# The new keys' scores of the sample attention, computed at the end of the prompt attention

### Which function is being tuned?

```python
def latent_attention(q_lat, q_rope, c, kr, q_pos, k_pos):
    s = (jnp.einsum('bqhr,bkr->bhqk', q_lat, c)
         + jnp.einsum('bqhp,bkp->bhqk', q_rope, kr)).astype(jnp.float32) * ATTN_SCALE
    s = jnp.where(k_pos[None, :] <= q_pos[:, None], s, -jnp.inf)
    pr = jax.nn.softmax(s, axis=-1).astype(c.dtype)
    return jnp.einsum('bhqk,bkr->bqhr', pr, c)
...
        c_all = jnp.concatenate([c_past.astype(c_new.dtype), c_new], axis=1)
        kr_all = jnp.concatenate([kr_past.astype(kr_new.dtype), kr_new], axis=1)
```

### What was edited?

The scores of the new keys are computed in the prompt attention, on TensorE in the iteration after the last step's scores (i = 32), into a free bank. VectorE adds the mask as its last instruction of that stage and writes the sums to a buffer of 64 x 64 numbers that both stages see. The sample attention keeps the maximum and what follows.

```diff
@@ stage_prompt_attention, TensorE, in the loop over i
                     if i + 5 < n_steps:
                         prep(*step(i + 5))
+                    if i == n_steps:
+                        pe.wait_ge(prep_out, 4 * HEADS)
+                        for b in range(NSEQ):
+                            at, o = slice(SEQ + TS * b, SEQ + TS * (b + 1)), banks[0:HEADS * TS, 6, TS * b:TS * (b + 1)]
+                            for r in range(2):
+                                pe.matmul(o, sb.qlS[:, r, b].rearrange("p h t -> p (h t)"), sb.cT[:, r, at], start=(r == 0), stop=False)
+                            mm = pe.matmul(o, sb.qrS[0:ROPE, b].rearrange("p h t -> p (h t)"), sb.krT[:, at], start=False, stop=True)
+                        mm.then_inc(fresh_ready, 1)
@@ stage_prompt_attention, VectorE, after its loop
+                dve.wait_ge(fresh_ready, 1)
+                NQ = HEADS * TS
+                dve.tensor_tensor(sb.fresh[:], banks[0:NQ, 6, 0:NS].rearrange("p (b t) -> p b t", b=NSEQ),
+                                  K[0:NQ, K_NEW + NS - TS:K_NEW + NS].unsqueeze(1).broadcast_to((NQ, NSEQ, TS)), ALU.add)
@@ stage_sample_attention
-        new = buf("new_scores", [NQ, NSEQ, TS])
+        new = sb.fresh
@@ stage_sample_attention, TensorE
-                def fresh():
-                    for b in range(NSEQ):
-                        at, o = slice(SEQ + TS * b, SEQ + TS * (b + 1)), banks[0:NQ, 7, TS * b:TS * (b + 1)]
-                        for r in range(2):
-                            pe.matmul(o, sb.qlS[:, r, b].rearrange("p h t -> p (h t)"), sb.cT[:, r, at], start=(r == 0), stop=False)
-                        mm = pe.matmul(o, sb.qrS[0:ROPE, b].rearrange("p h t -> p (h t)"), sb.krT[:, at], start=False, stop=True)
-                    mm.then_inc(fresh_ready, 1)
...
-                fresh()
                 for n in range(PAIRS + 1):
@@ stage_sample_attention, VectorE
                 dve.wait_ge(zeroed, 1)
-                dve.wait_ge(fresh_ready, 1)
-                dve.tensor_tensor(new[:], banks[0:NQ, 7, 0:NS].rearrange("p (b t) -> p b t", b=NSEQ),
-                                  K[0:NQ, K_NEW + NS - TS:K_NEW + NS].unsqueeze(1).broadcast_to((NQ, NSEQ, TS)), ALU.add).then_inc(fresh_put, 1)
+                dve.reduce_max(top_new[:], new[:], AX).then_inc(fresh_put, 1)
                 dve.wait_ge(fresh_put, 1)
-                dve.reduce_max(top_new[:], new[:], AX).then_inc(fresh_put, 1)
+                dve.tensor_scalar(neg[0:NQ, :, 0], top_new[:], -ATT_SCALE, None, ALU.mult).then_inc(fresh_put, 1)
                 dve.wait_ge(fresh_put, 2)
-                dve.tensor_scalar(neg[0:NQ, :, 0], top_new[:], -ATT_SCALE, None, ALU.mult).then_inc(fresh_put, 1)
-                dve.wait_ge(fresh_put, 3)
@@ program
+            sb.fresh = abuf("fresh", [HEADS * TS, NSEQ, TS])
```

More of the change, by code:

```diff
@@ L395, in stage_prompt_attention @@
         prep_ready, prep_out, prep_low = sem("prep_ready"), sem("prep_out"), sem("prep_low")
-        kr_high, kr_low = sem("kr_high"), sem("kr_low")
+        kr_high, kr_low, fresh_ready = sem("kr_high"), sem("kr_low"), sem("fresh_ready")
         scored, maxed, vec, expd, normed = sem("scored"), sem("maxed"), sem("vec2"), sem("expd"), sem("normed")
@@ L677, in stage_sample_attention @@
         p_ready, p_out = [sem("p_ready0"), sem("p_ready1")], [sem("p_out0"), sem("p_out1")]
-        zeroed, fresh_ready, fresh_put, fresh_expd, fresh_turned, fresh_out = (sem(n) for n in (
-            "zeroed3", "fresh_ready", "fresh_put", "fresh_expd", "fresh_turned", "fresh_out"))
+        zeroed, fresh_put, fresh_expd, fresh_turned, fresh_out = (sem(n) for n in (
+            "zeroed3", "fresh_put", "fresh_expd", "fresh_turned", "fresh_out"))
         maxed, negd, expd, alphad, pv_done, pv_out = (sem(n) for n in ("maxed", "negd", "expd", "alphad", "pv_done", "pv_out"))
```

### What does the profiler show before the change?

One profiled execution on the slowest core, in us unless ns is written; L12 is line 12 of the kernel. 1 busy time (PEld: TensorE's weight loads), 2 busy tenths in 40 slices (PEclk: granted clock), 3 DMA queues, 4 the chain that ended last, 5 costly groups with the idle time before them and its releaser, 6 DMA issues. The chain is left out here.

```text
span 2550.8 us, 38623 instructions
## 1 busy us (share of the span) xinstructions
PE 2367.5 (93%) x14519; PEld 1894.0 (74%) x14519; DVE 1846.6 (72%) x2273; ACT 1319.0 (52%) x1412; POOL 479.1 (19%) x413
## 2 busy tenths in 40 slices
PE   8898889989969898699888999999999999999997
PEld 4485657989945444399767788888888888888885
DVE  2575557237747676534557889999999999999998
ACT  1351114223325544431234777777777777777775
POOL 0002220000013233200116321122211222122214
PEclk9997998989979899799988999999999999999999
DMA  5105552312241443222626999999999999999995
GB/s 165 64 11 191 212 218 73 95 60 83 67 147 32 130 136 96 68 78 83 203 99 220 391 395 392 386 382 379 377 387 382 377 376 376 388 384 371 381 386 201
DMA packets 248483, 589.29 MB, mean 231 GB/s; under 512 B 28913, under 2 KB 120306, under 8 KB 243890
## 3 DMA queue, kind: packets, MB, share of 16 engines
q1 hardware_dynamic: 230826, 510.26, 54.0%
q0 software_dynamic: 17536, 77.36, 9.9%
HBM read 551.77 MB, written 35.80 MB: 230 GB/s over the span
## 5 line engine op out<-in xcount | busy, mean ns | idle before, releaser
L2581 DVE TENSOR_TENSOR w_lo<-w_raw,w_hi 128x2048 fp32r<-128x2048 f32 x291 | 660.2, 2290 | 53.9 <-ACT w_hi L2531 51.8
L2531 ACT ACTIVATE w_hi<-w_raw 128x2048 fp32r<-128x2048 f32 x288 | 550.1, 1916 | 129.6 <-PE banks L2459 103.9
L2459 PE MATMUL banks<-w_hi,x_hi 128*128 128x512 f32 x1024 | 319.9, 394 | 2.2 <-DVEq L2620 2.2
L2459 PE MATMUL banks<-w_lo,x_hi 128*128 128x512 f32 x1024 | 316.9, 391 | 0.0
L2459 PE MATMUL banks<-w_hi,x_lo 128*128 128x512 f32 x1024 | 316.3, 390 | 0.0
L2581 DVE TENSOR_TENSOR w_lo<-mergedT,w_hi 128x2048 fp32r<-128x2048 f32 x96 | 220.1, 2293 | 40.7 <-ACT w_hi L2531 40.7
L2459 PEld LDWEIGHTS banks<-w_hi,x_lo 128*128 128x128 f32 x1024 | 192.8, 188 | 41.0
L2459 PEld LDWEIGHTS banks<-w_lo,x_hi 128*128 128x128 f32 x1024 | 192.8, 188 | 40.8
L2459 PEld LDWEIGHTS banks<-w_hi,x_hi 128*128 128x128 f32 x1024 | 190.5, 189 | 40.2 <-DVEq L2620 2.3
L2407 POOL DMA_INDIRECT y_sum<-xT,to_row x31 | 51.0, 1644 | 830.6 <-ACT xT L2563 791.9
L2531 ACT ACTIVATE w_hi<-mergedT 128x2048 fp32r<-128x2048 f32 x96 | 183.8, 1915 | 33.8 <-PE banks L2459 30.5
(11 more groups left out here) (495 smaller groups left out, 4590.7 us busy)
## 6 DMA issues: line engine op xcount, KB each, us to landing
w_raw<-in_exp_w_gu SPq DMA_DIRECT2D x196, 1024.0 KB
w_raw<-in_exp_w_down SPq DMA_DIRECT2D x96, 1024.0 KB, 8.8
mergedT<-in_exp_w_gu SPq DMA_DIRECT2D x64, 1024.0 KB
mergedT<-in_exp_w_down SPq DMA_DIRECT2D x32, 1024.0 KB, 8.7
w_x<-in_w_in SPq DMA_DIRECT2D x11, 1024.0 KB
out<-h SPq DMA_DIRECT2D x20, 512.0 KB, 2.6
wz<-in_w_in SPq DMA_DIRECT2D x4, 2048.0 KB
dec<-acs_rows SPq DMA_DIRECT2D x16, 512.0 KB, 3.9
```

What stands on the lines that cost most here:

```text
L2459: mm = pe.matmul(banks[:, bank + c, :], x[:, k, :], part[:, s % NHI, j, c * 512:(c + 1) * 512], start=start, stop=last)
L2531: act.activation(w_hi[:, s % NHI], raw(s, par), ACT.Copy).then_inc(hi_ready, 1)
L2581: dve.tensor_tensor(w_lo[:, s % NHI], raw(s, par), w_hi[:, s % NHI].bitcast(F32), ALU.subtract).then_inc(lo_ready, 1)
```

### What were the times without the change?

| | us |
|---|---|
| median of 3 runs | 2549.55 |
| lowest, highest | 2544.48, 2557.62 |
| the profiled execution, time | 2552.52 |
| the profiled execution, span | 2550.8 |
| TensorE busy | 2367.5 (93%) |
| VectorE busy | 1846.6 (72%) |
| ScalarE busy | 1319.0 (52%) |

### Faster or slower?

New time over old: 1.0033, so close to no change.

The changed kernel took 2559.91 us (median of 23 runs, 2554.25 to 2568.48) against 2552.44 us for the kernel before (23 runs, 2544.48 to 2559.75). The ratio is 1.0033, with a 95% interval of 1.0023 to 1.0042, which is 8.4 us more (5.9 to 10.7 us); the two medians lie 7.5 us apart. It is within half a per cent, and clear of zero. Measured once more, in another series of runs, the ratio was 1.0046 (1.0030 to 1.0062), 11.7 us.

The account below looks back on a forecast made before the run. TensorE's program order was taken to bound the prompt attention's tail, and the query transfer the sample attention's start. The groups' 8 x 0.54 = 4.3 us, with nothing absorbed later, led to 2553.5 us, range 2546 to 2561 us.

Parts of the forecast that it names:

- Step 1: Start of the sample attention: removing the eight groups (5.97 us) frees TensorE, but the large products, waiting for queries, begin no earlier.
- Step 2: Tail of the prompt attention: the groups stand ahead of the last transposes, and all that follows on TensorE moves back by their length.
- Step 3: Prompt attention on TensorE: the shift is 8 x 0.54 = 4.3 us at full clock, at most the 5.97 us of before.
- Step 4: After the prompt stage: nothing later absorbs the +4.3 us, as stages follow one another.
- The gain named as possible: Start of the sample attention: TensorE, idle there, finds instructions or data earlier; up to 6 us return, giving 2548 us.
- The slowest case: Sample attention: idle start keeps half clock well into the second product; 5.97 us plus some 7 us give 2563 us.

### Why was the prediction right in its direction and its range, and off in one term?

The main cause of the 8.4 us is the eight groups of short products standing in TensorE's program order ahead of the last transposes of the prompt attention, where nothing hides them. All times here are counted from SyncE's first transfer of the queries to DRAM, ahead of the change: the sample attention began 6.86 us later than before. With the groups left out of both stages it began 0.08 us later, and the kernel took 0.9988 of the time before (0.9976 to 0.9999). At the end of the sample attention the changed kernel was 7.9 us later. "The second execution" below is a second profiled execution of the same changed kernel.

- Step 1, that taking the groups out of the sample attention frees nothing, since the first large product waits for the queries: this held. It started 5.59 us after the query fetch instead of 5.99, with 7.06 us of idle TensorE in front. Fetching the queries in the stage before let it start 2.48 us after the stage's start, and the first maximum over the scores came 3.3 us earlier in the stage. Computing the groups a second time at the old place left the kernel at 1.0032 of before (1.0015 to 1.0049), when the change alone had 1.0046 (1.0030 to 1.0062). One thing stays open: without the groups anywhere the kernel was 3.1 us faster than before (0.3 to 6.1 us), though at the end of the sample attention its trace was 0.4 us later.
- Step 2, that everything behind the groups moves back by their length: this held in kind. The last transposes began 5.19 us later, where the groups took 5.29 us, and 5.87 us later in the second execution. The probabilities for these transposes came just before: in the kernel before, the first weight load waited 0.20 us for them, and the groups could use 0.10 us of such time.
- Step 3, the size, +4.3 us at full clock: this term was mis-sized. It reckoned every group at the 0.54 us of the first two. The later groups are 0.84 us apart (199.09 to 199.93), as the granted clock fell to 0.50 among them; the eight took 5.29 us (5.96 us in the second execution). And the sum took the tail behind them at its old 3.02 us, while with the clock at half level for most of it, it took 4.56 us (4.95 us in the second execution). The delay of the transposes (5.19 and 5.87 us), the longer tail (1.54 and 1.93 us) and the mask's addition at the stage's end (0.13 and 0.12 us), which the sum put at nothing, make 6.86 and 7.92 us. With the groups behind the tail instead, the tail took 3.02 us again and the stage began 5.06 us later than before. The trace of before had shown the fall of the clock during these groups (granted clock 0.94 from 200 to 202 us, 0.50 from 202 to 204 us), and so the cost of whatever is put behind them could have been read from it. The prediction had named 5.97 us as the most that the groups could take, and left the tail at its old speed.
- Step 4, that nothing absorbs the shift: this held. At the last copy of the sample attention the change was 7.9 us later than before (9.2 us in the second execution), 1.07 us more than at the stage's start. That further 1.07 us is in no step. It may belong to TensorE's idle start: with the groups at the stage's start, in the kernel before and in the one that computes them in both places, the stretch from the first maximum to the last took 189.4 us, and in all five traces with an idle start 190.8 to 191.8 us. This was not settled.
- The gain named as possible, up to 6 us from instructions or data found earlier, did not come: the first large product started 0.40 us earlier after the fetch. The slowest case, 2563 us from an idle start that keeps the clock low, did not come in the main measurement either; with the products left out the idle start did not lengthen the first pair (its maximum came 21.70 us after the query fetch, against 22.95 us).
- The median of 2559.91 us is inside the range of 2546 to 2561 us, near its end, and 6.4 us above the forecast of 2553.5 us. Of these, 2.9 us lie in the kernel before, whose median was 2549.55 us over the three runs known then and 2552.44 us over 23. The forecast was also 0.35 us under its own sum (2549.55 + 4.3 = 2553.85 us). Counted as a ratio the loss was 8.4 us, twice the 4.3 us of the sum; the width of the range, and not the sum, took that in.

The Trainium skill, page "TensorE: Matmul & The Clock Gate", section "What's actually happening", says that "the default state is throttled, and activity releases the throttle". If activity is read as the profile's busy time, the traces here do not agree, and they decide: in the changed kernel TensorE was busy 4.00 us of 4.00 us with short products at a granted clock of 0.74, and 2.00 us of 2.00 us in the 2 us that followed, at 0.50.

### What carries over to other kernels?

Before work is moved off the start of a stage, look at what ends last there: work that runs under a transfer costs little or nothing where it is, and costs its full length where the engine has other work behind it. If it must move, the place that costs least is one where the engine waits: spread over four steps of the prompt attention the same products delayed the next stage by 3.15 us instead of 6.86. And products that in the trace are followed by a fall of the clock should not be priced by their first ones, nor put ahead of a chain that pays for the lower clock; when the transfer that ends last is the true limit, moving that is the change to try (2.48 instead of 5.59 us to the first large product). Here that did not make up for the groups' new place: with the queries fetched early as well, the kernel was still 5.9 us slower than before (2.6 to 9.4 us). The early fetch together with a cheaper place for the groups was not tried.

### What did the runs show of the hardware?

- The busy share did not tell what the clock does. From 202 to 204 us before, TensorE was busy 2.00 us of 2.00 with the 8-column products, at a granted clock of 0.50; spread in pairs between the products of four steps, the same groups left it at 1.00 from 184 to 202 us.
- The moments at which the clock falls and rises differ from one execution of the same kernel to the next: the groups took 5.29 us and the tail 4.56 us in one, 5.96 and 4.95 us in the other, about 1 us more in all. From 204 to 206 us, in the tail, the granted clock was 0.82 in the one and 0.50 in the other.
- The 16 steps of the sample attention are not equally long though their work alternates regularly. Windows of all engines in the kernel before (PE, PEld, DVE, ACT, POOL busy, granted clock, DMA share, GB/s), two steps that are cut at VectorE's second instruction of each maximum:

```profile
261.97:275.23 13.26, 11.96 (x206) 7.75 (x204) 7.54 (x10) 2.47 (x5) 3.78 (x4) 1.00 0.59 220
275.23:289.78 14.55, 13.27 (x205) 9.20 (x203) 7.60 (x10) 2.67 (x7) 3.78 (x4) 0.88 0.49 187
```

The long step is the one with a granted clock of 0.88. Between the first maximum and the last the kernel before has four steps of over 14.3 us, the first trace of the change five. That stretch takes 1.5 us more there, the first pair 0.4 us less, and so the stage 1.07 us more. All five traces in which TensorE is idle at the stage's start until the queries come have five such steps; the two with the groups there (the kernel before, and the one that computes them in both places) have four, and the one with the queries fetched early three. What links the two was not shown.
